# A two-layer encoder trunk on eight cores: preparation in halves, a narrower gated unit, a new seam and a new attention order

**Trace summary.** The page is one execution under the profiler, slowest core; times in us unless marked ns, Lnnn a source line. Parts: engine busy times, 40 slices in busy tenths (PEclk is TensorE's granted clock), DMA queues, the critical chain, the costliest instruction groups (busy, mean ns, idle before and its releaser), DMA issues.

```text
span 459.7 us, 10479 instructions; the slowest of 8 cores (455.1 to 459.7 us)
## 1 busy us (share of the span) xinstructions
PE 409.8 (89%) x4209; PEld 325.4 (71%) x4209; DVE 319.9 (70%) x699; ACT 244.5 (53%) x480; POOL 23.7 (5%) x25
## 2 busy tenths in 40 slices
PE   0834788899999799999999999999998999999995
PEld 0614676778998699999999999999575344444531
DVE  6997878777877689999999977666249203333421
ACT  2596232269666387878788856556046124333320
POOL 2002252300000000000000000000000000000000
PEclk9975999999999799999999999999999999999999
DMA  8910474457986059999897878776987999999200
GB/s 208 329 64 1 89 118 95 74 93 216 325 288 218 30 166 264 290 311 230 278 297 237 289 247 276 215 222 220 297 313 242 314 352 286 323 344 337 118 0 23
DMA packets 30683, 99.30 MB, mean 216 GB/s; under 512 B 3563, under 2 KB 13101, under 8 KB 25261
## 3 DMA queue, kind: packets, MB, share of 16 engines
q1 hardware_dynamic: 29117, 96.07, 68.5%
q10 hardware_dynamic: 1520, 2.58, 1.7%
HBM read 97.40 MB, written 1.25 MB: 215 GB/s over the span
## 4 chain that ended last, share of the span: by engine, by line
PE 84%; DVE 6%; ACT 6%; issue 2%; DMA 1%; ACTq 0%
PE ps L994 30%; PE ps L995 14%; PE ps L1062 12%; PE ps L1070 6%; PE ps L1272 4%; PE ps L905 4%; PE ps L892 3%; PE ps L947 2%; PE ps L919 1%; ACT win L625 1%; PE ps L941 1%; PE ps L1077 1%; PE ps L1033 1%; DMA small<-par_small 1%; ACT bpad L615 1%
## 5 line engine op out<-in xcount | busy, mean ns | idle before, releaser
L1480 DVE TENSOR_TENSOR w_lo<-raw,w_hi 128x1024 fp32r<-128x1024 f32 (+1 forms) x88 | 105.1, 1198 | 24.8 <-ACT w_hi L668 24.4
L994 PE MATMUL ps<-xu,w_hi 128*128 128x424 f32 x352 | 110.0, 376 | 3.4 <-DVE xu L1527 3.4
L668 ACT ACTIVATE w_hi<-raw 128x1024 fp32r<-128x1024 f32 (+1 forms) x88 | 90.9, 1036 | 28.1 <-PE ps L995 27.8
L995 PE MATMUL ps<-xu,w_lo 128*128 128x212 f32 x352 | 92.6, 263 | 0.0
L994 PEld LDWEIGHTS ps<-xu,w_hi 128*128 128x128 f32 x352 | 67.8, 192 | 5.5 <-issue 3.7
L995 PEld LDWEIGHTS ps<-xu,w_lo 128*128 128x128 f32 x352 | 68.7, 195 | 0.0
L994 PE MATMUL ps<-act,w_hi 128*128 128x420 f32 x176 | 53.2, 368 | 0.0
L995 PE MATMUL ps<-act,w_lo 128*128 128x210 f32 x176 | 45.5, 259 | 0.0
L994 PE MATMUL ps<-xg,w_hi 128*128 128x432 f32 x128 | 39.7, 373 | 0.0
L995 PEld LDWEIGHTS ps<-act,w_lo 128*128 128x128 f32 x176 | 33.6, 191 | 0.0
L994 PEld LDWEIGHTS ps<-act,w_hi 128*128 128x128 f32 x176 | 33.0, 188 | 0.5
(11 more groups left out here) (314 smaller groups left out, 685.3 us busy)
## 6 DMA issues: line engine op xcount, KB each, us to landing
raw<-w_up SPq DMA_DIRECT2D x44, 512.0 KB, 5.7
raw<-w_glu SPq DMA_DIRECT2D x16, 512.0 KB, 10.8
raw<-w_dn SPq DMA_DIRECT2D x16, 448.0 KB, 4.7
big_act<-w_up SPq DMA_DIRECT2D x7, 1024.0 KB, 11.8
big<-w_up SPq DMA_DIRECT2D x6, 1024.0 KB, 16.5
big_raw<-w_up SPq DMA_DIRECT2D x5, 1024.0 KB, 13.1
big<-w_dn SPq DMA_DIRECT2D x5, 1024.0 KB, 15.4
toep<-kern_scratch SPq DMA_DIRECT2D x64, 64.0 KB, 3.1
```

The source lines that it names most:

```text
L668: run(w_hi[:, s % NSPL, 0:n], raw_of(s), ACT.Copy).then_inc(hi_done, 1)
L994: mm(acc_of(a, 2 * n), hi, x[:, k, :, :].rearrange("p e n -> p (e n)"), start=start, stop=False)
L995: return mm(acc_of(a, n), lo, x[:, k, 0, 0:n], start=False, stop=stop)
L1480: tt(w_lo[:, s % NSPL, n], raw_of(s)[:, n], f32(w_hi[:, s % NSPL, n]), ALU.subtract).then_inc(lo_done, 1)
```

**Starting point.**

| what | value |
|---|---|
| time, median of 3 runs | 462.28 us |
| profiled execution's own time | 461.95 us |
| its span, slowest of 8 cores | 459.7 us (cores 455.1 to 459.7) |
| TensorE busy | 409.8 us, 89% |
| VectorE busy | 319.9 us, 70% |
| ScalarE busy | 244.5 us, 53% |
| GpSimd busy | 23.7 us, 5% |
| DMA | 99.30 MB, mean 216 GB/s |
| TensorE's share of the chain that ended last | 84% |

**Computes.**

```python
def s5_mixer(u, ...):                     # layer 0, state space of 64 groups x 64 states
    lam_bar = jnp.exp(lam * step)
    b_bar = ((lam_bar - 1.0) / lam)[:, :, None] * b
    bu = jnp.einsum('blgh,gph->blgp', ug, b_bar)
    _, states = lax.associative_scan(_ssm_combine, (a, bu), axis=1)
    y = jnp.einsum('blgp,ghp->blgh', states, c).real.reshape(bsz, seq_len, D_MODEL)
    g = jax.nn.gelu(y + d_skip * u32)
    val, gate = jnp.split(g @ w_glu, 2, axis=-1)
    return val * jax.nn.sigmoid(gate)

def conv_ffn(h, w_up, conv_w, w_down):    # conv: causal, depthwise, width 3
    gate, val = jnp.split(conv(h @ w_up), 2, axis=-1)
    return (jax.nn.silu(gate) * val) @ w_down

# layer 0: h += s5_mixer(rms_norm(h)); h += conv_ffn(rms_norm(h))
# k, v = rms_norm(h) @ w_kv             (shared keys and values)
# layer 1: h += window_sink_attention(rms_norm(h), k, v); h += conv_ffn(rms_norm(h))
# return rms_norm(h)[:, N_META:]
```

**Modification.**

- Mixer: the turning angles are computed between the steps of the second exponential. Input terms, phases, decays and padded input maps are made for blocks 0 to 3 first, and for blocks 4 to 7 inside the loop over the blocks. Three quarters of the input are scaled on VectorE and one on ScalarE, inside the loop as well. The outputs of a block are split into the part from the states, which now comes first, and the Toeplitz part.
- Gelu writes its output with tokens innermost; the gated unit takes 210 columns in place of 216 and does a gate slab before its value slab.
- Seam: two up slabs run on the residual with its gain but without the inverse root (a buffer of their own, x0), and their sums are scaled afterwards; the next two run side by side on the normalised input.
- Second statistics: VectorE sums six tiles of squares, so that three products in place of eight remain.
- Attention: scores, transposes and products in a new order; GpSimd normalises three of four quads of probabilities. The rows of the past carry zero rows ahead of them, and the first up product of layer 1 waits for the own rows alone.

```diff
+
+            def mirrored(half, r, scale=1.0):
+
+                part = pairs_of(half)
+                return run(before(r)[:, part], after(min(r, 1))[:, part], ACT.Copy, scale=scale)
+
+            def negated(half):
+                part = pairs_of(half)
+                return run(after(2)[:, part], after(1)[:, part], ACT.Copy, scale=-1.0)
+
+            mirrored(0, 0)
...
-                ).then_inc(rhot_ready, 1)
...
-            for g2 in range(2):
-                part = slice(g2 * S, (g2 + 1) * S)
-                ins = run(bpad[part, :, :, :, g2, :].rearrange("p b n q h -> p (b n q) h"),
-                          bbar[part].rearrange("p b n q h -> p (b n q) h"), ACT.Copy)
-            ins.then_inc(bpad_ready, 1)
+            mirrored(0, 2)
+            negated(0).then_inc(phase_ready, 1)
+
+            def decays(half):
+
+                part = pairs_of(half)
+                run(rhot[:, part, 1:NV - 1], rho[:, part, None].to_broadcast([P, PAIRS // 2, NV - 2]), ACT.Copy
+                    ).then_inc(rhot_ready, 1)
+
+            def padded(half):
+
+                eng.wait_ge(bpad_zero, 1)
+                eng.wait_ge(bbar_ready, half + 1)
+                for g2 in range(2):
+                    part = slice(g2 * S, (g2 + 1) * S)
+                    ins = run(bpad[part, blocks_of(half), :, :, g2, :].rearrange("p b n q h -> p (b n q) h"),
+                              bbar[part, blocks_of(half)].rearrange("p b n q h -> p (b n q) h"), ACT.Copy)
+                ins.then_inc(bpad_ready, 1)
...
             map_copy(0, (0, 1))
+            eng.wait_ge(c0_full, 1)
+            run(c0[:, :, 0], c0_ps, ACT.Copy).then_inc(c0_ready, 1)
             map_copy(0, (2,))
+            decays(0)
+            padded(0)
+            eng.wait_ge(lam_parts, 1)
...
                 if i < NB - 2:
-                    for b in kernels_in(i):
-                        kern_copy(b)
-                if i >= LAG:
+                    kern_copy(i)
+                if LAG <= i != NB - 1:
                     y_copy(i - LAG)
+                if i == NB - 3:
+                    kern_copy(NB - 2)
                 if i + 1 < NB:
                     map_copy(i + 1, (2,))
-                if i == SBB + LAG:
+                if i == 0:
+                    decays(1)
+                    mirrored(1, 0)
+                    mirrored(1, 1, -1.0)
+                if i == 1:
+                    mirrored(1, 2)
+                    negated(1).then_inc(phase_ready, 1)
+                if 1 <= i <= SBB:
+                    eng.wait_ge(u_ready, 1)
+                    for c in range(SHARES[i - 1], SHARES[i]):
+                        part = u5[:, 3 * QG:G, c]
+                        ins = run(part, part, ACT.Copy, scale=rstd[:, c:c + 1])
+                    if i == SBB:
+                        ins.then_inc(u_ready, 1)
...
+                    other_half(NB - 3)
+                if i == NB - 2:
+                    split(0)
+                    other_half(NB - 1)
                     gelu(0, 0)
                     gelu(0, 1)
+                    y_copy(NB - 3)
                     xg_high(0)
-                if i == NB:
-                    for s in range(2):
-                        split(s)
+            split(1)
...
+            def unscaled_high(k):
+                eng.wait_ge(glu_done, k + 1)
+                run(x0[:, k, 0, :], h[:, k, UP0:HT], ACT.Copy, scale=gain(G_FFN0)[:, k:k + 1]).then_inc(xu_hi, 1)
...
-            def outputs(b):
-                pe.wait_ge(toep_in[b % NTOEP], 16 * T * (b // NTOEP + 1))
+            def outputs_far(b):
                 pe.wait_ge(z_ready, b + 1)
...
                 for r in range(2):
                     for x in range(2):
                         part = slice(x * S, (x + 1) * S)
                         for i in (0, 1 + r):
                             for n in range(PB):
-                                ins = mm(y_ps(b, n, x), zst[part, b % NZ, r, n, :],
-                                         cpow[part, b % NCP, i, n].rearrange("p k h -> p (k h)"),
-                                         start=False, stop=r == 1 and i == 2)
+                                mm(y_ps(b, n, x), zst[part, b % NZ, r, n, :],
+                                   cpow[part, b % NCP, i, n].rearrange("p k h -> p (k h)"),
+                                   start=r == 0 and i == 0, stop=False)
+
+            def outputs_near(b):
...
-                    additions(i)
+            for i in range(NB - 1):
+                additions(i)
                 if i == NB - 2:
                     kernels(NB - 1)
-                if i + 1 < NB:
...
-                if i >= LAG and i != NB - 1:
-                    outputs(i - LAG)
-                if i + 1 < NB:
-                    input_map(i + 1, (2,))
-                if i == NB - 2:
-                    additions(NB - 1)
-                    for half in range(2):
-                        transposed(0, half)
-                    outputs(i - LAG + 1)
+                    kernels(i)
+                if i >= LAG:
+                    outputs_near(i - LAG)
+                if i == NB - 3:
+                    kernels(NB - 2)
+                input_map(i + 1, (2,))
+                if 1 <= i < NB - 2:
+                    outputs_far(i - 1)
+            additions(NB - 1)
+            outputs_far(NB - 3)
+            for half in range(2):
+                transposed(0, half)
+            outputs_near(NB - 3)
+            for b in range(NB - 2, NB):
+                outputs_far(b)
+                outputs_near(b)
             for half in range(2):
                 transposed(1, half)
...
+            def statistics1():
+                for k in (0, KD - 2, KD - 1):
+                    if k == 0:
+                        pe.wait_ge(sq1_summed, KD - 3)
+                    else:
+                        pe.wait_ge(sq1_done, k + 1)
+                    ins = mm(stat_ps(ND), ones[:, :], sq[:, k, DN0:HT], start=k == 0, stop=k == KD - 1)
+                ins.then_inc(stat1_full, 1)
...
+            def statistics0(k0, k1):
+
+                for k in range(k0, k1):
+                    pe.wait_ge(sq0_done, k + 1 if k < KD - 2 else KD)
+                    ins = mm(stat_ps(NU), ones[:, :], sq[:, k, UP0:HT], start=k == 0, stop=k == KD - 1)
+                if k1 == KD:
+                    ins.then_inc(stat0_full, 1)
...
+            def up_tile(i, k, x, ready):
+                slab(S_UP + i, A_UP + i, NU, x, ready, by_tile, k, at=k, held=k < KD - 1)
+
+            UNSCALED, AHEAD = 2, 4
+            unscaled_ready = ready_of(xu_hi, xu_lo)
+
+            def scaled_ready(k):
+                pe.wait_ge(xu_hi, KD + k + 1)
+                pe.wait_ge(xu_lo, KD + k + 1)
+
+            statistics0(0, KD - 2)
+            up_tile(0, 0, x0, unscaled_ready)
+            statistics0(KD - 2, KD)
+            for k in range(1, KD):
+                up_tile(0, k, x0, unscaled_ready)
+            for k in range(KD):
+                up_tile(1, k, x0, None)
+            for k in range(KD):
+                for i in range(UNSCALED, AHEAD):
+                    up_tile(i, k, xu, scaled_ready)
             for i in range(AHEAD, 2 * KF):
                 slab(S_UP + i, A_UP + i, NU, xu)
 
@@ -1050,7 +1147,7 @@
 
             slab(S_KV, A_K, ND, xkv, ready_of(xkv_hi, xkv_lo))
             pe.wait_ge(stat0_read, 1)
-            statistics(sq1_done, DN0, ND, stat1_full)
+            statistics1()
             slab(S_KV + 1, A_K + 1, ND, xkv)
 
             def big_wait(n):
@@ -1071,12 +1168,10 @@
                              start=start, stop=stop)
                 return ins
 
-            def turned(bank, own, past_bank, past, tiles):
...
             transposes(2)
             output_projection(1)
+            transposes(3)
             product(2)
-            transposes(3)
+            product(3)
             output_projection(2)
-            product(3)
             output_projection(3)
             pe.wait_ge(h1_copied, 1)
...
+            def input_terms(half):
+
+                part, pairs = blocks_of(half), pairs_of(half)
+                cgv = [t[:, 0:PAIRS * HC // 2].rearrange("p (q h) -> p q h", q=PAIRS // 2) for t in cg]
...
+                tt(o_im, by_block(cgv[0]), by_block(b_im), ALU.mult)
+                link(tt(half_sum[1], cgv[1], b_re, ALU.mult))
+                tt(o_re, o_re, by_block(half_sum[0]), ALU.subtract)
+                link(tt(o_im, o_im, by_block(half_sum[1]), ALU.add))
+                tt(bbar[:, part, 0], o_re, o_im, ALU.add).then_inc(bbar_ready, 1)
+
...
-            output_maps(1)
-            dve.wait_ge(phase_ready, 1)
-            dve.wait_ge(rhot_ready, 1)
-            link(memset(phase[:, :, :, NV - 2], 0.0))
             for b in range(NB):
-                if b + 2 < NB:
-                    in_map(b + 2)
+                if b % SBB == 0:
+                    half = b // SBB
+                    dve.wait_ge(phase_ready, half + 1)
```

(109 more changed lines are left out.)

374 lines of the change are left out of this document (207 added, 167 removed).

**After the run.** Change in run time: -4.2%.

The changed kernel is faster: the ratio to the kernel before is 0.958, with a 95% interval of 0.955 to 0.961. It took 441.9 us (four runs, 441.7 to 443.3 us), the kernel before 460.9 to 462.3 us. (Comparisons leave out runs in which the cores of one die were granted a lower TensorE clock than the others, such as two of the changed kernel, which put its recorded median at 453.88 us.) The profiled execution's slowest core spans 440.1 us, the eight cores lie between 437.9 and 440.1 us.

What follows compares the result with a forecast made beforehand. The prediction saw TensorE waiting at the mixer's head and the seam, and bounding the gated unit. Savings of 5 + 1 + 6 + 1.7 + 1.5 = 15 us gave 447 us, range 439 to 456 us.

Steps and rivals of the forecast that it cites:

- the mixer: Head of the state space: preparing in halves lets ScalarE's copy follow the transposes; 5 us stay after VectorE's moved work.
- the gated unit: Stage bound by TensorE: its 128 pairs of products shrink from 648 to 630 columns, worth 1 us.
- the seam: Before the up projection: two slabs on unscaled input fill TensorE's wait, counted as 6 us.
- the second statistics: Of 16 halves taking 2.85 us, sums on VectorE leave 1.1 us: 1.7 us saved.
- attention: Attention's new order and a shorter wait before the second layer's up projection, together 1.5 us.
- up to 9 us: Mixer's head: ScalarE's copy of the turned maps at about 30 us instead of 39.13, worth up to 9 us.
- about 4 us: Mixer: part of the gain given back as some 8 us of VectorE work moves between already busy blocks.
- at stake: Seam before the up projection: about 7 us of TensorE idle time and 2 us of slow clock.
- The deduction of 3 us: Seam: only 6 us counted, since VectorE normalises the rest at 0.45 + 0.39 us a tile, against 0.6 us of products.
- The way to slower: Blocks and up slabs: VectorE, loaded with moved preparation and extra low parts, sets the pace; 466 us, slower given 0.03.

**Why the prediction was right, and where its terms were not.**

The forecast was 447 us, 439 to 456, faster by over 2%; the measured time is 441.9 us. It came true because the sum went over the waits of TensorE in the trace, stage by stage, and the main ones were shortened. The terms forecast were 5 us for the mixer, 1 for the gated unit, 6 for the seam, 1.7 for the second statistics and 1.5 for attention, 15 in all; measured in the mean of the cores they are 7.0, 0.7, 6.2, 1.8 and 2.6 us, 18.3 in all. (The slowest core gained 19.6 us, since the cores' spans lay 4.6 us apart before and 2.2 us after.) The steps that were mis-sized are the mixer's and attention's, and in the mixer's and the seam's two errors cancelled in part, which is luck.

**The main cause.** The gain is TensorE's idle time and slow clock in two places, the head of the mixer (7.0 us) and the seam before the up projection (6.2 us), with 4.4 us from the end of the first layer and attention. These are means over the eight cores, whose spans shortened by 18.3 us. Putting the old seam back alone cost 7.6 us, 449.5 us in all. Putting ScalarE's preparation (phases and decays of all blocks, the first padded maps, the powers) back ahead of its first map copy alone cost 8.9 us, 450.8 us in all.

**The mixer: "up to 9 us" for the earlier copy of block 0's map, "about 4 us" given back as VectorE's work moves between the blocks, 5 us stay.** Measured are 7.0 us, and both terms were too small. On the two profiled cores the first additions moved from 43.54 to 29.54 us, 14.0 us. The forecast moved ScalarE's copy alone, to about 30 us (27.42 measured, 39.13 before), and missed that the map itself would be turned 5.1 us sooner, from 26.29 us in place of 31.36. Of the 14.0 us, 3.4 were given back up to block 2, for the reason that the forecast had named: TensorE waited 4.33 us for block 2's map, behind the work that had moved into VectorE's loop. (Of the 3.69 us of scaling that the forecast moved there a third went to ScalarE.) Then the lead held until block 5 (11.1 us), and a further 3.3 us went before the gated unit, for which the forecast had no term. TensorE paused 1.22 and 1.12 us inside the additions of blocks 5 and 6 there, and the profile names no releaser; the cause stays open.

What makes the mixer's gain is shown in part. ScalarE's order is needed: with its work back ahead of the copy VectorE stood idle 8.03 us and the gated unit came 8.4 us later. It isn't enough: moving the copy ahead alone, on the kernel before, gained nothing (0.9986), because the next product then waited 4.10 us for the padded maps of all blocks, and ScalarE's part in halves gave 3.3 and 0.6 us on the two cores that can be read. VectorE's halves add 1 to 2 us (below). Some 3 us are left to parts of the change that no run took back. The traces point at two of them: the turning angles now fall between the steps of the exponential, so that the first input terms start at 20.74 us in place of 23.29 (0.6 us of it because only half of the powers are made before them), and a quarter of the scaling is off VectorE, which was busy 84.45 us before the gated unit in place of 87.96. That is argued and not shown.

**VectorE's preparation in halves.** With VectorE's preparation whole again the kernel took 450.5 us, and the easy reading is that the halves were worth 8.6 us. The trace showed GpSimd at work for 10.89 us beside block 0's rotation, and the rotation's scans at 2.88 us in place of 1.32. With GpSimd held back to one block's maps at a time, as in effect in the changed kernel, it took 443.2 and 443.4 us, and the gated unit was 1.7 us later than in the changed kernel. The halves themselves are worth 1 to 2 us; the remaining 5.9 us are the price of GpSimd working at the same time, which the changed kernel avoids by what its GpSimd waits for. The forecast had no term for it.

**The gated unit on 210 columns in place of 216: 1 us.** 0.7 us measured: from its first product to its last it took 38.6 us in place of 39.3, in the mean of the cores.

**The seam: 7 us of idle time and 2 us of slow clock "at stake", 6 us counted.** 6.2 us measured between the two kernels, 6.4 us with the old seam put back. The mechanism held: with the old seam TensorE idled 4.44 us, ran at a granted clock of 0.50 behind it, and lost 2.5 us to that. But the idle time was over-sized: TensorE busy 10.62 of 15 us leaves 4.4 us, not 7. (The 7.5 us from the gated unit's last product to the first up product hold 3.3 us of the statistics' products.) The deduction of 3 us, for VectorE normalising the other tiles in time, wasn't needed either: TensorE's only recorded wait among the up products was 0.2 us. The two errors made up for each other.

**The second statistics, on sums made by VectorE: 1.7 us.** 1.07 us of products in place of 2.85, so 1.8 us.

**Attention and the start of the second layer: 1.5 us.** About 2.6 us: the lead grew from 16.92 us at the first query product to 19.53 us at the second layer's first up product. TensorE's waits for the probabilities, their transposes, the residual rows and the first up input fell from 3.3 to 0.3 us, so the term comes to half of them. No run put the old order back, so the share of each part is not shown.

**The way to slower, VectorE setting the pace (466 us).** It did not happen. In the mixer VectorE was busy 98% of the time from 30 to 60 us, and TensorE waited 7.1 us for its maps and 1.3 us for ScalarE's copies before it turned the next map; in the kernel before these waits were 6.9 and 9.7 us. In the up projection VectorE was busy 100% from 165 to 245 us, but TensorE had no wait for it there.

**What to carry to other kernels.**

When a pipeline's first block waits behind preparation for all blocks, look at every engine that takes part and at what the product after the first one needs: moving one copy ahead gained nothing here. Then measure each engine's share apart: of the 7 us that the mixer gained, cutting VectorE's preparation in halves was worth 1 to 2. And follow the lead to the end of the stage: 14.0 us at the first block were 7.8 us at the last. When the order of one engine is changed, look at what the others wait for, since a semaphore that orders data also spaces two engines apart; here 5.9 of 7.6 us of an apparent cost were GpSimd running at the wrong moment. Where a statistic stands between two products, let the first products run on the unscaled input and scale their sums: the wait of 4.4 us was filled, and the 2.5 us of slow clock behind it went too.

**What the runs showed of the hardware that was not expected.**

VectorE's instructions slowed beside GpSimd only where both of their inputs were in SBUF: the two scans took 2.88 us for 1.32 and the products 1.05 to 1.23 us for 0.38, while those that read PSUM kept 0.70, 0.72 and 1.74 us. GpSimd's own nine took 10.89 us, 1.21 us each, where three with no such VectorE instruction beside them take 3.09 us, 1.03 each. The Trainium skill, page "SBUF — State Buffer", section "SBUF: two separate sides", states that VectorE and GpSimd share a pair of ports as an exclusive lock, which a VectorE operation needs if it has two inputs in SBUF and GpSimd's operation reads SBUF, and that whichever starts first has it for the whole instruction. The trace agrees in which instructions slowed, and the kernel before shows the other engine losing: a map product of VectorE with both inputs in SBUF (win_t<-lam,bbar, from 80.97 us) kept its 1.75 us, and GpSimd's three, from 81.13 us on, took 4.55 us in place of 3.09, all of it on the first, 2.51 us.

A wait of a few us on TensorE cost more than itself. Behind the 4.44 us at the old seam the clock was granted at 0.50 (1.2 GHz), and behind the 4.33 us that the changed kernel still waits for block 2's map it is 0.68 from 40 to 50 us. From 50 us on the changed kernel had 1.00 in every window read.
